# Building the convolution's shifted tile with 8 transfers from 128 partitions in place of 16 transfers from 16 partitions

**Trace summary.** How to read it: one execution, slowest core, us unless ns; L and a number is a source line. 1 busy time by engine, 2 the same in 40 slices (tenths; PEclk the granted TensorE clock), 3 DMA queues, 4 the chain that set the end, 5 groups by cost and what they waited for, 6 DMA issues and landing times.

```text
span 2620.6 us, 45583 instructions; the slowest of 8 cores (2608.9 to 2620.6 us)
## 1 busy us (share of the span) xinstructions
PE 2510.2 (96%) x17096; PEld 1274.5 (49%) x17096; DVE 1126.4 (43%) x1796; ACT 647.0 (25%) x1244; POOL 246.1 (9%) x261
## 2 busy tenths in 40 slices
PE   5899999999989999999899999999999999999998
PEld 2445555555544445555444444544444444444443
DVE  5544173746431112233254422463726354463726
ACT  4553253434620001222275001401010100001013
POOL 1000133333220000000000000000000000000000
PEclk9999999999999999999999999999999999999999
DMA  9297489898874469999645565463344343543333
GB/s 229 38 200 133 67 193 203 195 201 207 180 171 85 71 77 164 195 187 181 138 65 129 97 137 84 87 104 65 65 78 80 69 65 66 85 76 65 65 65 137
DMA packets 233755, 314.35 MB, mean 120 GB/s; under 512 B 10917, under 2 KB 185253, under 8 KB 228869
## 3 DMA queue, kind: packets, MB, share of 16 engines
q0 software_dynamic: 161952, 163.91, 42.2%
q1 hardware_dynamic: 71590, 147.53, 19.0%
HBM read 399.29 MB, written 48.76 MB: 171 GB/s over the span
## 4 chain that ended last, share of the span: by engine, by line
PE 85%; DMA 4%; SPq 3%; ACT 3%; DVE 3%; issue 2%; DVEq 0%; ACTq 0%; POOL 0%; POOLq 0%
PE bank L896 66%; SPq L2657 3%; PE bank L1106 3%; PE tbank L1106 2%; PE tbank L1094 2%; PE bank L1094 2%; PE bank L1073 2%; PE tbank L1073 2%; PE bank L1360 1%; DMA U<-ub 1%; DMA m_x<-x_main 1%; PE bankOS L896 1%; PE bank L1280 1%; DMA p_x<-x_pre 1%; DMA S0z<-sg_in 0%
## 5 line engine op out<-in xcount | busy, mean ns | idle before, releaser
L896 PE MATMUL bank<-hfT,wslot 128*128 128x512 bf16 (+1 forms) x3072 | 473.8, 317 | 0.0
L896 PE MATMUL bank<-hT,wslot 128*128 128x512 bf16 (+1 forms) x2368 | 433.5, 345 | 1.1 <-ACT cv L1735 0.8
L896 PE MATMUL bank<-wslot,fT 128*128 128x512 bf16 x1920 | 422.0, 379 | 0.0
L2409 DVE TENSOR_TENSOR x<-bank,x 128x512 f32<-128x512 f32 x480 | 330.6, 691 | 92.3 <-DVE x L2409 62.8
L896 PEld LDWEIGHTS bank<-hfT,wslot 128*128 128x128 bf16 x3072 | 230.7, 98 | 243.7 <-issue 2.9
L896 PEld LDWEIGHTS bank<-hT,wslot 128*128 128x128 bf16 x2368 | 200.4, 98 | 227.8 <-issue 6.1
L896 PEld LDWEIGHTS bank<-wslot,fT 128*128 128x128 bf16 x1920 | 186.6, 98 | 226.2 <-issue 3.3
L1839 ACT ACTIVATE xs<-bank 128x512 f32<-128x512 f32 (+1 forms) x192 | 84.2, 471 | 797.5 <-PE bank L896 796.3
L2397 DVE SCALAR_TENSOR_TENSOR fT<-bank,xs 128x512 bf16<-128x512 f32 (+1 forms) x192 | 97.1, 533 | 373.2 <-ACT xs L1839 373.1
L2520 POOL DMA_DIRECT2D wslot<-w_in x74 | 71.6, 970 | 774.2 <-PE bank L896 308.3
L896 PE MATMUL bank<-oT,wslot 128*128 128x512 bf16 (+1 forms) x768 | 121.2, 320 | 2.5 <-DVE oT L2141 2.5
(11 more groups left out here) (290 smaller groups left out, 2763.6 us busy)
## 6 DMA issues: line engine op xcount, KB each, us to landing
wslot<-w_ff POOLq DMA_DIRECT2D x31, 2048.0 KB, 14.6
wslot<-w_in POOLq DMA_DIRECT2D x14, 2048.0 KB, 21.6
U<-ub SPq DMA_DIRECT2D x256, 100.0 KB, 5.0
wslot<-w_in POOLq DMA_DIRECT2D x44, 512.0 KB, 11.6
wslot<-w_in POOLq DMA_DIRECT2D x18, 1024.0 KB, 19.7
S0p<-sg_in SPq DMA_DIRECT2D x32, 512.0 KB, 6.0
sg_s<-S0p SPq DMA_DIRECT2D x32, 512.0 KB, 6.4
S0q<-sg_in SPq DMA_DIRECT2D x24, 512.0 KB, 7.3
```

What stands on the lines that cost most here:

```text
L896: ins = e.matmul(out, lhsT=l, rhs=r, start=(i == 0), stop=(i == n - 1))
L2409: e.tensor_tensor(out=x1[tb][:, cg * 512:(cg + 1) * 512], in0=pbank[B.of[key]], in1=x1[tb][:, cg * 512:(cg + 1) * 512], op=ALU.add).then_i ...
```

**Starting point.**

- time, median of 3 runs: 2625.33 us (2624.41 to 2625.98)
- span of the profiled execution, slowest core (core 3): 2620.6 us (all cores: 2608.9 to 2620.6)
- busy share of the span: PE, DVE, ACT, POOL: 96%, 43%, 25%, 9%
- granted TensorE clock, mean of a core: 0.990 to 0.993
- 1000 to 1100 us: PE busy, DMA share: 94.42 us, 0.95
- 1100 to 1200 us: PE busy, DMA share: 97.70 us, 0.96
- 1200 to 1290 us: PE busy, DMA share: 79.63 us of 90, 0.92
- wait of the taps for `U`, cores 0 to 7: 7.2, 11.0, 8.7, 13.9, 14.5, 9.0, 8.4, 12.7 us
- span, cores 0 to 7: 2609.4, 2618.0, 2610.8, 2620.6, 2617.6, 2609.0, 2608.9, 2616.1 us

**Task.**

```python
z = rmsnorm(x, g_norm1) @ w_in                      # 14352 columns
q, k, v, g, a_lr, glu_a, glu_b, gate_a, gate_b = split(z)
...                                                 # gated linear attention -> y_a
u = glu_a * sigmoid(glu_b)                          # 2048 channels
u_ext = concatenate([s_conv, u], axis=1)            # 30 old rows first
c = depthwise_conv(u_ext, w_dw) + b_dw              # 31 taps, each channel by itself
y_b = silu(layernorm(c)) @ w_pw2
s_conv_new = u_ext[:, -30:]
x = x + (sigmoid(gate_a) * y_a + sigmoid(gate_b) * y_b) @ w_out
x = x + square(relu(rmsnorm(x) @ w_ff1)) @ w_ff2
```

**Patch.** The eight groups j of 16 channels in a block are no longer runs of 16 partitions of `ub` but every eighth partition: partition 8i + j holds channel i of group j. Then one transfer reads all 128 partitions of one parity at one offset and fills 16 partitions of `U`, all eight groups. There are 8 transfers for a block (2 parities x 4 offsets) in place of 16 (8 groups x 2 parities, with the 4 offsets inside one transfer). The rows that are copied stay 800 elements (1,600 bytes) long. The partitions of `U` are ordered by parity, offset, channel in place of parity, channel, offset. The host permutes the GLU columns of `w_in`, the taps, the constant tile and the old rows to match, and turns the new state back; the order of the convolution's output and everything behind it is as before. The host's permutations are no part of the time.

```diff
-        for _ in range(16):
+        for _ in range(8):
             ld_u4[cc % 2].plan(cc)
...
-            for j in range(8):
-                for f in range(2):
-                    s = ub[cc % 2][16 * j:16 * j + 16, f, :]
-                    shifted = bass.AP(s.tensor, s.offset, [list(s.ap[0]), [1, 4], [1, 800]])
-                    e.dma_start(out=U[cc % 2][64 * f:64 * f + 64, j, :], in_=shifted).then_inc(ld_u4[cc % 2].sem, 16)
+            for f in range(2):
+                for s in range(4):
+                    r = 64 * f + 16 * s
+                    e.dma_start(out=U[cc % 2][r:r + 16, :, :], in_=ub[cc % 2][:, f, s:s + 800]).then_inc(ld_u4[cc % 2].sem, 16)
...
-    c[:, K_ID16:K_ID16 + 16] = np.tile(np.repeat(np.eye(16, dtype=np.float32), 4, axis=0), (2, 1))
+    c[:, K_ID16:K_ID16 + 16] = np.tile(np.eye(16, dtype=np.float32), (8, 1))
...
+    glu = f(w_in)[0][:, C_GLUA:C_GLUA + 4096].reshape(D, 32, 8, 16).transpose(0, 1, 3, 2).reshape(D, 4096)
+    w_all = np.concatenate([f(w_in)[0][:, :C_GLUA], glu, f(w_in)[0][:, C_GLUA + 4096:]], axis=1)
...
-    wdw_t = np.ascontiguousarray(steps.reshape(2, 4, 4, 2, 16, 8, 16).transpose(3, 6, 2, 4, 5, 1, 0)).reshape(128, 16, 64)
+    wdw_t = np.ascontiguousarray(steps.reshape(2, 4, 4, 2, 16, 8, 16).transpose(3, 2, 6, 4, 5, 1, 0)).reshape(128, 16, 64)
...
-        m["sc_tr"] = np.ascontiguousarray(m["sc_in"].reshape(16, 15, 2, 16, 128).transpose(3, 4, 2, 0, 1).reshape(16, 128, 480))
+        m["sc_tr"] = np.ascontiguousarray(m["sc_in"].reshape(16, 15, 2, 16, 8, 16).transpose(3, 5, 4, 2, 0, 1).reshape(16, 128, 480))
...
-    un = [R[c]["u_new"].reshape(128, 16, 96) for c in range(8)]
+    un = [R[c]["u_new"].reshape(16, 8, 16, 96).transpose(1, 0, 2, 3).reshape(128, 16, 96) for c in range(8)]
```

More of the change, by code:

```diff
@@ L2797 @@
     steps = np.stack([taps[1:33], taps[0:32]])
-    wdw_t = np.ascontiguousarray(steps.reshape(2, 4, 4, 2, 16, 8, 16).transpose(3, 6, 2, 4, 5, 1, 0)).reshape(128, 16, 64)
+    wdw_t = np.ascontiguousarray(steps.reshape(2, 4, 4, 2, 16, 8, 16).transpose(3, 2, 6, 4, 5, 1, 0)).reshape(128, 16, 64)
     bdw_t = np.ascontiguousarray(np.repeat(f(b_dw)[0].reshape(16, 2, 64), 2, axis=2).transpose(2, 0, 1)).reshape(128, 32)
     shared = {
-        "w_in": f(w_in)[0], "w_a2": f(w_a2)[0], "b_at": np.ascontiguousarray(f(b_a)[0].reshape(8, 128).T), "ggn": f(g_gla_norm)[0].reshape(1, 512),
+        "w_in": w_all, "w_a2": f(w_a2)[0], "b_at": np.ascontiguousarray(f(b_a)[0].reshape(8, 128).T), "ggn": f(g_gla_norm)[0].reshape(1, 512),
         "w_o_gla": f(w_o_gla)[0], "wdw_t": wdw_t, "vec_t": vec_t, "bdw_t": bdw_t, "walr_t": walr_t,
```

**Outcome.** New time over old: 1.0163, so slower.

The changed kernel takes 1.0163 times the time of the kernel before (95% interval 1.014 to 1.0187), about 2668 us against 2624.9 us: 43 us slower (single executions: 2679.87, 2664.04 and 2661.82 us). In some executions of every kernel the cores of one die run at a lower granted clock and take longer; these are left out of times and ratios, and because cores 0 to 3 of the changed kernel's profiled execution show 0.973 to 0.978 against 0.985 to 0.987 on cores 4 to 7, whole spans (2663.2 to 2678.3 us and 2645.3 to 2654.7 us) are compared on cores 4 to 7.

The account below looks back on a forecast made before the run. TensorE bounds the kernel, its convolution taps waiting for transfers that build U. Of 13.9 us of waits 11 to 13 return, plus 1 to 2 us of pauses and clock loss: 2625.3 - 13 = 2612 us, range 2606 to 2622.

Parts of the forecast that it names:

- What bounded the kernel there: Convolution stage: TensorE bounds the kernel, its taps wait for U; slowest core loses 13.9 us, 11 to 13 expected back.
- Fewer issues: SyncE's copies into U: 8 of 16 issues go, about 5.8 us of each block's 11.69 us; about 0.6 us an issue.
- The landing: Copies into U: transfers twice as large land in 6 to 8 us, U complete 3 us before the taps need it.
- The way to the other side: Transfers writing 16 partitions drain slowly beside weights: U 2 us later in 15 blocks, about 2655 us; slower 0.07.
- The clock: Convolution stage: 1 to 2 us of short pauses and clock loss that follow the waits come back.

**Why the prediction was wrong: where the rows are written set the time, not how many issues there are.**

**The outcome.** The kernel was forecast to get 13 us faster, to 2612 us, and became 43 us slower (ratio 1.0163). The main cause is that each new transfer writes its rows into 16 neighbouring partitions of U, where the transfers before wrote 64. The 1,600-byte packets of U then take 175 ns in place of 113.5 ns, the copies of one block looked at end 20.6 us after their data in place of 17.1 us, and the taps on TensorE wait 39.4 us in place of 10.7 us on the average core. With the same eight transfers and only the written partitions moved 8 apart, packets take 106.6 ns and the kernel takes 0.9985 of the time before. With sixteen transfers of the old size that write 16 neighbouring partitions it takes 1.0186.

**What bounded the kernel there: right.** The forecast put the taps' wait for U at 7 to 15 us a core as the idle time to be won, in the convolution stage, with everything behind it unchanged. In the changed kernel the taps' stage grew by 32.1 us on core 7, of which 26.5 us are this wait.

**Fewer issues: right in size.** The forecast took 5.8 us off the issues of a block; in the block looked at SyncE was done 6.5 us after the data in place of 11.8 us, 5.3 us less. An issue of twice the bytes took about as long as one of half (median 0.61 and 0.60 us).

**The landing: the step that failed.** The forecast took a 200 KB transfer to land in 6 to 8 us because a load of 240 KB from HBM landed in 5.5 us. That load writes all 128 partitions, so it says nothing of a transfer that writes 16. The median landing was 12.2 us in the stage, and the last one of the block looked at came 14.67 us after its issue. The load from which this term was read had about the right size and the wrong shape of destination. The shape is not all of the miss: with the written partitions spread, the last landing still took 9.94 us, with eight transfers following each other in about half the time. (The forecast also counted the landing from the end of the last issue, where the rows count it from the issue's start, 0.6 us earlier; that is no part of the miss.)

**The way to the other side: right in kind, too small in chance.** The forecast named a transfer into 16 partitions that drains slowly beside the weights, and priced it as 2 us in each of 15 blocks, 2655 us, with a chance of 0.07. The waits grew by 28.7 us on the average core, near those 30 us but made otherwise: the delay was 3.4 us in the block looked at, and the taps waited mainly in every second block (4.74 us at 1151.37 us and 3.63 us at 1109.45 us, none at 1128.75 us). The copies of the blocks between were as late, their last packets 18.7 to 21.1 us after the first issue. But their taps came 21.8 us after the data in place of 16.1 us, because the wait before them had put them off. A late block thus pays for the next one. The rest of the 43 us lies outside the waits: on core 7 PE's busy time in the stage rose by 7.6 us, and the stage had started 3.0 us later before any of its copies was issued, which no run explains.

**Even the good form wins little.** With the same eight transfers and the written partitions spread, the kernel gained 0.15%, not 0.5%. DMA was busy for 92 to 96% of this stage before the change. The last transfer of a block was issued 5.0 us earlier, and its landing took 9.94 us in place of 5.93, so that of 17.1 us from data to complete tile 1.0 us went away. What was forecast as a saving of issue time became time in the DMA queues. Nor did the pace of sixteen issues make the waits by itself: with the sixteen transfers of before and the fetch of the GLU's weights cut to a sixteenth, the last packet of a block ended 12.8 to 14.8 us after the first issue, and the taps of the slowest core did not wait for U from 1010 to 1225 us, where the kernel before lost 7.0 us.

**It needs the weights too.** With the fetch of the GLU's weights cut to a sixteenth, the narrow writes cost 1.6 us of waits in 215 us of the stage, against 22.7 us in the changed kernel over the same stretch of time. The last packet of a block then ended 14.1 to 15.4 us after the first issue, inside the 16 us that the taps leave; beside the whole weights it was 18.4 to 22.4 us, and the weights themselves landed after 31.8 us in place of 18.2 us. The kernel with that cut and narrow writes still took 2633.25 us; of the 15.7 us that its slowest core waited for U, 14.1 us came after 1225 us, beside the next stage's whole weights.

**Why neighbours are slow: argued, not shown.** Written partitions 2 apart, within 31 partitions, were as fast as 8 apart (110.0 and 106.6 ns, waits of 11.3 and 11.1 us on the slowest core), so the span does not count. Side by side, 16 partitions are 4 groups of four; 2 apart they reach 8 groups and 8 apart 16, and the 64 neighbouring partitions of the kernel before are 16 groups. Groups of two would sort the forms in the same way, so the size of the group is not shown by the runs. The Trainium skill, SBUF — State Buffer, Door 1: The DMA port swizzle, has four neighbouring partitions share one of 16 DMA ports and the bandwidth go by the number of ports that a transfer reaches. By that rule, the runs agree: 4 ports in the slow forms, 8 in the others. By its figure of 27.2 GB/s a port, the 1.64 MB of a block through 4 ports at a time would take about 15 us, an estimate. Measured with little weight traffic, the packets of a block took 12.5 to 14.2 us from the first to the last, less than that estimate; beside the weights they took 13.2 to 18.1 us (from the second block on). No run here counted ports themselves, and by the same rule none reached more than 8 with these copies.

**The clock.** Behind the pauses TensorE is slower: in the block looked at the taps took 3.40 us in place of 1.95 us, and on the slowest core the granted clock of 985 to 1290 us fell from 0.98 to 0.95. On core 7 PE's busy time for the same stage rose by 7.6 us. The forecast had 1 to 2 us of clock loss coming back; it did not price what longer waits would add.

**What to carry to other kernels.**

Before merging small SBUF copies, write down for each form which partitions one transfer reads and writes: here 16 neighbouring partitions were a slow place to write, and the same 16 rows spread 2 or 8 apart were not, for no more than another order of rows. Take the landing time from a row whose destination has the same shape, and with as many transfers around it, not from one with the same bytes. Here, where DMA was busy for over 90% of the stage, an issue 5.0 us earlier made the tile complete only 1.0 us earlier.

**What the runs showed that was not expected.**

Reading shows a like effect in the packets' times, but weaker. With the sixteen transfers of before, but their 16 source partitions 8 apart in place of side by side, U's packets took 82.5 ns in place of 113.5 ns and SyncE's queue held the engines 43.2% in place of 50.2%. The time did not change (2625.43 us, one execution), and the waits for U were 6.0 to 11.9 us in place of 7.2 to 14.5 us.

A packet's recorded time is not its cost in throughput. With little weight traffic beside them, U's packets took longer (194.6 ns with narrow writes, 145.0 ns with the copies of before) and yet landed sooner (median 9.0 and 3.3 us in place of 12.2 and 5.3). Packet times are fit for comparing forms only under the same traffic.

Part of what the weights cost comes before the first packet: with little weight traffic the first packet of a block started 1.2 to 1.7 us after the first issue, in the changed kernel beside the weights 3.1 to 6.9 us after it (core 3, from the second block on).
